# One row order for expert weights, tokens and gate activations: row 8p+k on partition p instead of row 128k+p

**Profiler page.** One profiled execution on the slowest core, in us unless ns is written; L12 is line 12 of the kernel. 1 busy time (PEld: TensorE's weight loads), 2 busy tenths in 40 slices (PEclk: granted clock), 3 DMA queues, 4 the chain that ended last, 5 costly groups with the idle time before them and its releaser, 6 DMA issues.

```text
span 928.0 us, 16530 instructions
## 1 busy us (share of the span) xinstructions
PE 852.6 (92%) x5345; PEld 646.9 (70%) x5345; DVE 551.7 (59%) x1045; ACT 458.9 (49%) x782; POOL 170.9 (18%) x220
## 2 busy tenths in 40 slices
PE   6679999999999898999959999899999999999896
PEld 4478889988989788898849997674434343434474
DVE  2676878787787878788864542374333242423544
ACT  2476786877778786878773321362111111111243
POOL 0034325352423324252300000032000000000000
PEclk9879998999999999999969999989999999999998
DMA  8146382827456282827265504957999999999501
GB/s 218 46 98 167 85 222 71 229 77 212 111 133 173 74 231 68 232 73 217 84 188 171 169 23 121 370 226 261 391 394 394 393 395 393 396 392 396 179 1 51
DMA packets 208602, 188.53 MB, mean 203 GB/s; under 512 B 8000, under 2 KB 166392, under 8 KB 208568
## 3 DMA queue, kind: packets, MB, share of 16 engines
q1 hardware_dynamic: 206116, 186.53, 62.4%
q10 hardware_dynamic: 2452, 1.57, 0.6%
HBM read 176.88 MB, written 11.21 MB: 203 GB/s over the span
## 4 chain that ended last, share of the span: by engine, by line
PE 74%; DVE 12%; ACT 6%; issue 5%; DMA 1%; DVEq 1%; ACTq 0%; SPq 0%
PE bank L1813 12%; PE bank L1503 7%; PE bank L1844 6%; PE bank L1504 6%; PE bank L1505 6%; PE bank L1670 5%; PE bank L1769 4%; PE bank L1576 3%; PE bank L1699 3%; PE bank L1864 3%; PE bank L1674 3%; PE bank L1570 2%; DVE cv L1112 1%; PE bank L1763 1%; DVE arena L1229 1%
## 5 line engine op out<-in xcount | busy, mean ns | idle before, releaser
L1503 PE MATMUL bank<-h_hi,whi 128*128 128x288 f32 x640 | 199.0, 311 | 13.7 <-DVE wlo L1047 13.5
L1504 PE MATMUL bank<-h_lo,whi 128*128 128x288 f32 x640 | 191.7, 299 | 0.0
L1505 PE MATMUL bank<-h_hi,wlo 128*128 128x288 f32 x640 | 191.0, 298 | 0.0
L1503 PEld LDWEIGHTS bank<-h_hi,whi 128*128 128x128 f32 x640 | 123.0, 192 | 23.3 <-DVE wlo L1047 17.3
L1398 DVE TENSOR_TENSOR xT<-xT,bank 128x288 f32<-128x288 f32 x128 | 49.6, 449 | 147.0 <-PE bank L1769 146.8
L1047 DVE TENSOR_TENSOR wlo<-wb,whi 128x1024 fp32r<-128x1024 f32 x82 | 108.4, 1323 | 27.3 <-ACT whi L733 20.1
L1504 PEld LDWEIGHTS bank<-h_lo,whi 128*128 128x128 f32 x640 | 123.4, 193 | 0.8
L1505 PEld LDWEIGHTS bank<-h_hi,wlo 128*128 128x128 f32 x640 | 123.1, 192 | 0.0
L733 ACT ACTIVATE whi<-wb 128x1024 fp32r<-128x1024 f32 x82 | 86.9, 1061 | 27.1 <-PE bank L1505 14.3
L974 ACT ACTIVATE Gs<-bank 128x512 f32<-128x512 f32 x16 | 9.6, 597 | 139.2 <-PE bank L1813 139.2
L1844 PE MATMUL bank<-wb,a_T 128*64 128x512 f32 x256 | 58.5, 598 | 4.7 <-DVE a_T L1407 4.7
(11 more groups left out here) (388 smaller groups left out, 1602.1 us busy)
## 6 DMA issues: line engine op xcount, KB each, us to landing
wb<-in_w SPq DMA_DIRECT2D x80, 1024.0 KB, 12.6
wb<-in_w_in SPq DMA_DIRECT2D x80, 512.0 KB, 3.9
wb3a<-in_w SPq DMA_DIRECT2D x16, 1024.0 KB, 12.5
arena<-in_state_ssd SPq DMA_DIRECT2D x16, 512.0 KB, 5.8
out_new_ssd_s<-arena SPq DMA_DIRECT2D x16, 512.0 KB, 5.9
wb<-in_w_br_ssd SPq DMA_DIRECT2D x16, 512.0 KB, 3.7
wb<-in_w_br_lru SPq DMA_DIRECT2D x8, 512.0 KB, 4.2
wb<-in_w_out SPq DMA_DIRECT2D x8, 512.0 KB, 4.3
```

The lines of the kernel that those rows point to most:

```text
L1503: mm(bP[i % 2][:, 0:T], hi, h_hi[:, k, :], start=(k == 0), stop=False)
L1504: mm(bP[i % 2][:, 0:T], hi, h_lo[:, k, :], start=False, stop=False)
L1505: ins = mm(bP[i % 2][:, 0:T], lo, h_hi[:, k, :], start=False, stop=(k == KC - 1))
```

**Timings so far.**

| what | value |
|---|---|
| time, median of 3 (lowest to highest) | 929.39 us (926.02 to 931.17) |
| the profiled execution: time, span | 929.79 us, 928.0 us |
| PE busy over the span | 852.6 us (92%) |
| DVE, ACT, POOL busy | 551.7, 458.9, 170.9 us |
| HBM read over the span | 176.88 MB |
| expert weights, transfers issued | x80 and x16, 1024.0 KB each, 12.6 and 12.5 us to landing |
| L1813 (w1 and w3 matmuls), share of the chain that ended last | 12% |
| L1844 (w2 matmuls), share of that chain | 6% |

**Task.**

```python
def hier_moe(h, w_rg, b_rg, w_re, b_re, w1, w3, w2):
    ...
    combine = jnp.sum(jax.nn.one_hot(e_id, N_EXPERTS, dtype=jnp.float32) * w[..., None], axis=1).astype(h.dtype)
    out = jnp.zeros_like(t)                      # t: 288 tokens x 1024
    for e in range(N_EXPERTS):                   # w1[e], w3[e]: 1024 x 512; w2[e]: 512 x 1024
        act = jax.nn.silu(t @ w1[e]) * (t @ w3[e])
        out = out + (combine[:, e:e + 1] * act) @ w2[e]
    return out.reshape(bsz, L, D)
```

**Modification.** The rows of each expert matrix are divided over partitions the other way: partition p holds rows 8p to 8p+7 of w1 and w3 (4p to 4p+3 of w2) instead of rows p, 128+p, and so on. In device memory what one partition takes in one transfer is then 8 KB in one piece, where it was four pieces of 2 KB (w1, w3) or two of 4 KB (w2). The contraction needs the same order in the other operand. So ScalarE writes each half chunk of tokens so that block k holds the columns 8a+k, and writes `Gs` so that block f holds the columns 4c+f: its reads from PSUM stay in order, its writes go 512 bytes apart from one element to the next. As each half of the tokens now writes into all blocks, GpSimd's subtraction waits for both halves of a chunk.

```diff
-        w1 = a["w1"].rearrange("l e (k p) f -> (l e) p k f", p=P)
-        w3 = a["w3"].rearrange("l e (k p) f -> (l e) p k f", p=P)
-        w2 = a["w2"].rearrange("l e (k p) n -> (l e) p k n", p=P)
+        w1 = a["w1"].rearrange("l e (p k) f -> (l e) p k f", p=P)
+        w3 = a["w3"].rearrange("l e (p k) f -> (l e) p k f", p=P)
+        w2 = a["w2"].rearrange("l e (p k) n -> (l e) p k n", p=P)
...
             for i in range(6):
                 c, cols = i // 2, slice(512 * (i % 2), 512 * (i % 2) + 512)
-                pool.wait_ge(tok_f32, i + 1)
-                pool.wait_ge(act_mid.sem, act_mid.at(f"hi{i}"))
+                pool.wait_ge(tok_f32, 2 * c + 2)
+                pool.wait_ge(act_mid.sem, act_mid.at(f"hi{2 * c + 1}"))
                 eng.tensor_tensor(htok_lo(c, True)[:, cols], htok_lo(c, False)[:, cols], htok[:, c, cols].bitcast(F32), ALU.subtract).then_inc(tok_lo, 1)
...
                 act.wait_ge(pe_mid.sem, pe_mid.at(f"ht{i}"))
-                cols = slice(512 * hf, 512 * hf + 512)
-                act_f(htok_lo(c, False)[:, cols], R4[i % 4][0:TB, :], ACT.Identity, scale=rsF[0:TB, c:c + 1]).then_inc(tok_f32, 1)
-                ch.step(act_f(htok[:, c, cols], R4[i % 4][0:TB, :], ACT.Identity, scale=rsF[0:TB, c:c + 1]), act_mid, f"hi{i}")
+                src = R4[i % 4][0:TB, :].rearrange("t (a b) -> t a b", b=KC)
+
+                def by_block(h):
+                    return h.rearrange("t (b a) -> t a b", b=KC)[:, 64 * hf:64 * hf + 64, :]
+
+                act_f(by_block(htok_lo(c, False)), src, ACT.Identity, scale=rsF[0:TB, c:c + 1]).then_inc(tok_f32, 1)
+                ch.step(act_f(by_block(htok[:, c, :]), src, ACT.Identity, scale=rsF[0:TB, c:c + 1]), act_mid, f"hi{i}")
...
                     act.wait_ge(w_free.sem, w_free.at(q, 4 * j + 2))
-                    act_f(Gs[:], bG[:, :], ACT.Copy).then_inc(ga_out.sem, 1)
+                    act_f(Gs[:].rearrange("p (f c) -> p c f", f=FC), bG[:, :].rearrange("p (c f) -> p c f", f=FC), ACT.Copy).then_inc(ga_out.sem, 1)
```

**After the run.** New time over old: 1.0123, so slower.

| | before | after |
|---|---|---|
| time, median (lowest to highest) | 929.29 us (926.02 to 931.17) | 942.41 us (938.49 to 943.79) |
| ratio after / before, 95% interval | | 1.0123 (1.0099 to 1.0146) |
| profiled execution: time, span | 929.79, 928.0 us | 941.19, 939.4 us |
| expert weights, us to landing | 12.6 and 12.5 | 8.2 and 8.4 |
| ScalarE's copy to `Gs`, mean of 16 | 597 ns | 1097 ns |

A forecast was written before the change was run, and what follows sets the result against it. The prediction took TensorE to set the pace in the expert steps, with no wait for weights. It summed 929.4 + 0 + 0, plus 0.6 us for a slightly longer copy, to 930.0 us, range 926 to 936.

The forecast's parts named there:

- TensorE sets the pace and waits for no weights, so longer pieces bring 0 us: Expert steps: TensorE busy 24.4 to 24.65 of 25 us, weights there each time; savings on transfers nobody waits for, 0 us.
- The copy to `Gs` has no slack, so what it gains in length the step gains too: ScalarE's 0.60 us copy in each expert step, transposes 0.10 us behind it: each tenth gained costs 16 x 0.1 = 1.6 us.
- A write with this stride goes at unchanged speed: ScalarE's writes 512 bytes apart: no row shows one, speed taken as unchanged in the likeliest case, 0.6 us put on top.
- Added time on the token writes is on the path as well: Before the first gather: twelve writes of 0.67 us, then copies ending at 617.64 us, gather at 617.78 us; added time counts.
- A strided write at half speed would give 946 us: Strongest rival, ScalarE's writes: 9.6 us for `Gs`, up to 7 us for tokens; slower by over 0.5% had chance 0.22.
- GpSimd's stricter wait costs nothing: Token stage: GpSimd starts at 612.43 us, long after the last token write, so waiting for both halves adds nothing.

**Why the prediction was wrong.**

The forecast was 930.0 us with a range of 926 to 936; the kernel took 942.4 us. The main cause of the loss is ScalarE's copy to `Gs`: written one element at a time 512 bytes apart, it lasts 1.10 us instead of 0.60 us, and TensorE waits for it in each of the 16 expert steps. With that copy and w2's row order put back, and the rest of the change kept, the kernel took 933.3 us, 9.1 us less, and the step fell from 16.02 us to 15.52 us. The rest of the loss is in the main the token writes, slowed in the same way.

- **TensorE sets the pace and waits for no weights, so longer pieces bring 0 us.** Right, within the noise. With the weights' new row order alone the kernel took 930.6 us, 1.0004 of before (0.9988 to 1.0021), although a transfer landed in 8.5 us instead of 12.6 us. The DMA engines looked full at 392 GB/s before, but they were ahead of TensorE all the time; what they gained went into SyncE's wait for free buffers (127.3 us behind the w1/w3 matmuls instead of 110.2 us), and the step stayed at 15.52 us.
- **The copy to `Gs` has no slack, so what it gains in length the step gains too.** Right, nearly in size: it grew by 0.50 us and the step by 0.50 us, 8.0 us in 16 steps. By medians the copy's share is 9.1 us (copy put back, against the change) to 9.6 us (copy and w2's order changed alone, against before); by the ratios to the kernel before (1.0123 for the change, 1.0041 with the copy put back) it is 7.6 us. These lie around the 8.0 us of the steps, within the spread of runs.
- **A write with this stride goes at unchanged speed.** This is the step that failed, and it alone moved the sum. No row of before showed such a write. The forecast put 0.6 us on it for the whole kernel; the whole change cost 13.1 us by the medians, with the layout itself at nothing. In a kernel that wrote `Gs` in another pattern in each step, the copy took 0.60 us in order, 0.64 us in pairs 512 bytes apart, and 1.06 to 1.13 us with single 4-byte elements 16, 32, 64 or 512 bytes apart. The Trainium skill, in "SBUF — State Buffer", section "Door 1: The DMA port swizzle", says that SBUF has lines of 16 bytes, and that full bandwidth needs at least two accesses in a row to hit the same line. The measured step between 8 bytes (0.66 us, two elements in such a line) and 16 bytes (1.09 us, one in a line) agrees with it. The same box gives 4 fp32 as how far one can stride for free; here a step of 4 fp32, 16 bytes, already took 1.09 us instead of 0.60 us, and the measurement decides. The runs show the cost by pattern; that the lines are its mechanism is the page's account.
- **Added time on the token writes is on the path as well.** Half right. The twelve writes take 12.4 us instead of 7.7 us, 4.7 us more, but with them in order (and w1 and w3 in their old row order) the kernel took 939.0 us, 3.4 us less than the change, and with the copy to `Gs` in order and the tokens scattered it took 3.9 us more than before. In the traces the stretch from the first write to the experts is 28.7 us in three kernels with scattered writes and 25.5 us in two with writes in order. Before, it was 26.8 us: the copies behind the writes waited for TensorE, 1.06 + 1.07 + 0.36 us for the first three, at a granted clock of 0.50 (1.2 GHz) from 605 to 610 us; after, they run back to back from 613.78 us, so part of the delay goes into those gaps. The gather waits in the code for the last of these copies, and starts 0.14 to 0.15 us behind it in both kernels. In the kernel after the profile names VectorE as its releaser, by a sum that ends 0.02 us before the gather; the gather does not wait for that sum.
- **A strided write at half speed would give 946 us.** This rival came close and had too little weight: slower by over 0.5% had a chance of 0.22, and the range ended at 936 us. It was too high since the copy grew by 0.50 us and not 0.60 us (1.6 us in 16 steps), and since the token writes cost 3.2 to 3.9 us and not 7 us.
- **GpSimd's stricter wait costs nothing.** Not tested by itself. GpSimd starts at 613.75 us, right behind the last token write (613.76 us), instead of 612.43 us, and ends at 622.10 us; TensorE's matmuls on the last remainder (`hlastR`) start at 625.80 us, and no row shows TensorE waiting for it.

**What to carry to other kernels.**

Before a layout change for longer DMA pieces, ask who waits for the transfers: DMA engines at 392 GB/s and a share of 1.04 were still not what ended the steps, and faster ones only waited longer. When a reordering must be paid by an engine, look at the elements' distance on the side that is written, and keep at least two 4-byte elements in a row close together (0.64 us against 1.09 us here); in the copy to `Gs` the same reordering made on the PSUM read, with the write in order, took 0.60 us, as if nothing were reordered. (That kernel had it in two of 16 steps; the whole change with the stride on the read was not run.) A copy on which a matmul waits within 0.1 us should be costed by a measured row of its very pattern, and where there is none, the range has to hold both speeds.

**What the runs showed of the hardware that was not expected.**

- The cost of ScalarE's scattered write does not grow with the distance from 16 to 512 bytes: it is (1097 - 597) ns / 512 = 0.98 ns for each element at 512 bytes, and nearly the same at 16 bytes (1.09 us for the copy).
- Pieces of 8 KB raised what the DMA engines move while buffers are free from 388 GB/s to 423 to 429 GB/s (590 to 600 us, pieces of 2 and 4 KB against 8 KB). The Trainium skill, in "DMA: Bandwidth & Descriptors", section "Where 436 GB/s comes from", gives 435.2 GB/s as the ceiling of the ports; the highest window of ten microseconds in these runs, 429 GB/s, stays under it, and single windows of five microseconds reach it within the rounding (435 GB/s).
- TensorE's granted clock falls between 580 and 625 us in all kernels, at other places in each: 0.50 (1.2 GHz) from 605 to 610 us before; a mean of 0.83 from 580 to 590 us after, behind an idle time of 1.06 us, where 16 matmuls took 5.84 us instead of 4.13 us; 0.66 from 620 to 625 us with the weights' order alone. Before, an idle time of 1.03 us at the same place was followed by no drop. The four runs of the changed kernel go by the mean clock: 938.49 us at 0.966, 941.19 us at 0.963, 943.63 and 943.79 us at 0.959. The others do so only loosely: the 18 runs of the kernel before that stand beside the experiments have 928.96 us at 0.960 and 930.91 us at 0.964. What decides the place of the drops stays open, and it is one reason why a difference of one or two microseconds between these kernels is not assigned to a cause here. Another is time gained or lost ahead of the changed code, as the 3.7 us at 562 us in the trace with the weights' order alone.
